# Level products of a recurrence placed behind the scores and value products of a turn

**Profile.** One profiled execution on the slowest core, in us unless ns is written; L12 is line 12 of the kernel. 1 busy time (PEld: TensorE's weight loads), 2 busy tenths in 40 slices (PEclk: granted clock), 3 DMA queues, 4 the chain that ended last, 5 costly groups with the idle time before them and its releaser, 6 DMA issues.

```text
span 1220.4 us, 30115 instructions
## 1 busy us (share of the span) xinstructions
PE 1197.9 (98%) x12037; PEld 1118.1 (92%) x12037; DVE 882.0 (72%) x1660; ACT 582.0 (48%) x1086; POOL 102.5 (8%) x248
## 2 busy tenths in 40 slices
PE   9999999999999999999999999999999999999998
PEld 8999999999999999997666666599999999999998
DVE  6889848847959899746675676645789748838944
ACT  6354424524534344527776766634254425414534
POOL 1000000000013000001312522123000000000000
PEclk9999999999999999999999999999999999999999
DMA  8133333223334454366999997623133333233322
GB/s 213 52 87 104 113 95 101 87 90 104 96 98 156 127 134 104 105 242 205 326 347 371 360 363 249 227 89 86 53 99 102 103 95 105 87 107 83 96 79 74
DMA packets 195634, 177.39 MB, mean 145 GB/s; under 512 B 11921, under 2 KB 157874, under 8 KB 195250
## 3 DMA queue, kind: packets, MB, share of 16 engines
q1 hardware_dynamic: 194338, 171.93, 44.8%
q0 software_dynamic: 1104, 3.67, 0.9%
q10 hardware_dynamic: 64, 0.02, 0.0%
HBM read 164.42 MB, written 11.16 MB: 144 GB/s over the span
## 4 chain that ended last, share of the span: by engine, by line
PE 87%; DVE 5%; issue 3%; ACT 2%; SPq 2%; DMA 1%; POOL 0%; ACTq 0%; DVEq 0%
PE ps L2405 37%; PE ps L2267 33%; PE ps L1076 3%; PE ps L1161 2%; PE ps L2497 2%; SPq L672 2%; PE ps L1176 1%; PE ps L834 1%; PE ps L1001 1%; PE ps L1021 1%; PE ps L1041 1%; PE ps L2513 0%; DMA w_raw<-in_w_in_mix 0%; DMA gain_rows<-in_norm_final 0%; PE ps L982 0%
## 5 line engine op out<-in xcount | busy, mean ns | idle before, releaser
L2405 PE MATMUL ps<-b_lo,z_hi 128*128 128x272 f32 x1232 | 357.8, 290 | 0.0
L2405 PE MATMUL ps<-b_hi,z_lo 128*128 128x272 f32 x1008 | 290.6, 288 | 0.0
L2405 PE MATMUL ps<-b_hi,z_hi 128*128 128x272 f32 x1008 | 290.2, 288 | 0.0
L2405 PEld LDWEIGHTS ps<-b_lo,z_hi 128*128 128x128 f32 x1232 | 231.2, 188 | 0.0
L2405 PEld LDWEIGHTS ps<-b_hi,z_hi 128*128 128x128 f32 x1008 | 190.1, 189 | 0.0
L2405 PEld LDWEIGHTS ps<-b_hi,z_lo 128*128 128x128 f32 x1008 | 189.8, 188 | 0.0
L2562 ACT ACTIVATE w_hi<-w_raw 128x1536 fp32r<-128x1536 f32 (+2 forms) x48 | 74.7, 1556 | 161.8 <-PE ps L2267 161.8
L2267 PE MATMUL ps<-g_hi,w_hi 128*128 128x272 f32 x704 | 148.0, 289 | 0.3 <-DVE g_lo L2906 0.3
L2267 PE MATMUL ps<-g_lo,w_hi 128*128 128x272 f32 x704 | 147.6, 288 | 0.0
L2267 PE MATMUL ps<-g_hi,w_lo 128*128 128x272 f32 x704 | 146.7, 287 | 0.0
L3038 DVE SCALAR_TENSOR_TENSOR xT<-ps,xT 128x544 f32<-128x544 f32 x70 | 47.4, 718 | 97.9 <-PE ps L2267 97.9
(11 more groups left out here) (443 smaller groups left out, 2437.9 us busy)
## 6 DMA issues: line engine op xcount, KB each, us to landing
w_raw<-in_ffn_w_in SPq DMA_DIRECT2D x87, 512.0 KB, 5.0
d_keys<-in_cache_k SPq DMA_DIRECT2D x128, 256.0 KB, 5.6
d_values<-in_cache_v SPq DMA_DIRECT2D x124, 256.0 KB, 6.4
w_raw<-in_ffn_w_out SPq DMA_DIRECT2D x48, 384.0 KB, 3.6
w_raw<-in_w_in_mix SPq DMA_DIRECT2D x28, 512.0 KB, 4.8
w_raw<-in_ffn_w_out SPq DMA_DIRECT2D x16, 256.0 KB, 2.9
w_raw<-in_w_out_mix SPq DMA_DIRECT2D x8, 512.0 KB, 5.8
x_scratch<-xT SPq DMA_DIRECT2D x1, 2176.0 KB, 7.8
```

The costliest lines, as they stand in the source:

```text
L2405: mm = pe.matmul(bank(out), w[j][:, a, k * P:(k + 1) * P], x, start=(k == 0 and n_pass == 0 and not more), stop=(k == KB - 1 and n_pass == ...
```

**Starting point.**

| what | value |
|---|---|
| measured time, median of 3 | 1223.08 us (1221.3 to 1223.83) |
| span of the profiled execution | 1220.4 us |
| TensorE (PE) busy | 1197.9 us, 98% |
| VectorE (DVE) busy | 882.0 us, 72% |
| ScalarE (ACT) busy | 582.0 us, 48% |
| chain that ended last | PE 87%, DVE 5%, issue 3%, ACT 2% |
| level products (L834) in the chain | not among the lines named |
| granted TensorE clock | 9 (full) in all 40 slices |

**Reference program.**

```python
# recurrence (HGRN2), per head, chunks of the prompt
a_cum = cumsum(logf)
scores[t, s] = sum_d q[t, d] * k[s, d] * exp(a_cum[t, d] - a_cum[s, d])   # s <= t
o = scores @ v + (q * exp(a_cum)) @ s_prev
s_new = exp(a_last) * s_prev + (k * exp(a_last - a_cum)).T @ v
# cached attention of the new tokens, 8 sequences, 8 heads of 64
s_past = q @ k_past.T + cq + suffix
p = softmax([s_past, s_new]); o = p_past @ v_past + p_new @ v
```

**Modification.** The call that issues a turn's level products moves from the head of TensorE's turn to behind the turn's scores and value products. Nothing changes in the other engines' programs, in the waits or in what is computed.

```diff
         def mix_tensor(pe, gated_product):
             pe.wait_ge(drained, 2 * P_MIX_OUT - 1)
             for x in range(TURNS):
-                levels_tensor(pe, x)
                 keys_tensor(pe, x)
                 if x == 0:
                     pe.wait_ge(drained, 2 * P_MIX_OUT)
                     pe.wait_ge(gates_done, 2 * H_HG + 1)
                 if x != 3:
                     rows_tensor(pe, x)
                 products_tensor(pe, x)
+                levels_tensor(pe, x)
                 if x == 3:
                     rows_tensor(pe, x)
                 late_rows_tensor(pe, x)
```

**Outcome.** Run time went up by 1.5%.

| kernel | median | runs | ratio to before (95% interval) |
|---|---|---|---|
| before | 1221.51 us | 5, 1221.13 to 1223.83 | |
| the change | 1240.79 us | 5, 1237.53 to 1244.03 | 1.0154 (1.0139 to 1.0169) |

What follows compares the result with a forecast made beforehand. The prediction took the tensor engine to set the pace in the merged run. Minus 1 us of gain plus 2 us of VectorE cost made about one us slower: 1224.0 us, range 1219.0 to 1228.5.

Steps and rivals of the forecast that it cites:

- TensorE sets the pace: Merged run, about 555 to 665 us: tensor engine busy 18 to 20 us of each 20, vector engine 11 to 16.
- The gain: Before level products: 13.0 us of issue time, mostly moving to key transposes and a later group; at most 1 to 2 us saved.
- The cost on VectorE: VectorE gets level products about 1.9 us later in the turn, shifting all its later work; 1 to 4 us, less slack.
- the states of a head: Where VectorE was waiting, these come about 0.8 to 1.3 us later; four heads and eight state turns could show some.
- The turn that it took its price from: VectorE woken at 583.50, head's states ended at 587.1; the tensor engine waited 0.42 us for them at 587.44.
- the slack of other turns: In other turns, slack takes back an unstated part of the 1 to 4 us delay from VectorE's later work.
- The other side of the bet: Before level products: 13.0 us of issue time were hidden waits, half or more covered; about 1217 us; faster overall 0.27.

**Why the prediction was wrong.**

**The main cause.** The level products (one head's products of queries and keys, a group in each turn) came later in TensorE's turn while VectorE's program kept its level work near the head of its own turn, so VectorE waited for them (36.4 us instead of 19.2) while steps whose results other engines needed stood in order behind that wait. The costliest were the row maxima of the cached attention: ScalarE's exponential waited for them (21.8 us instead of 9.4), its key copies stood behind the exponential, and TensorE stalled 10.1 us instead of 1.0 us for those copies. Runs show this: with TensorE's program unchanged and VectorE's level work moved back behind the maxima, state and decode work, the kernel took 1224.44 us, 2.5 us over the kernel before instead of 19. With only the maxima put ahead of the level work it took 1228.81 us, 6.7 us over. The same reordering of maxima in the old kernel gained nothing (1.6 us slower).

**What bounds the kernel.** That TensorE sets the pace was right for the kernel before. After the change it did so no longer: it idled 21.4 us up to its last level product, against 6.8.

**The gain.** The prediction held that 13.0 us of issue time in front of the level products (idle time for which the profile names no cause) would move to other groups, with 1 to 2 us saved. 2.4 us are left there, and only 2.6 of the 10.6 us reappear in front of key transposes, whose issue time on the weight loads rose from 4.2 to 6.8 us (555 to 690 us). Over all groups the issue time on weight loads fell from 28.3 to 18.2 us, so most of what went did not come back elsewhere. On the matmul side the waits listed as issue add up to 5.3 us before and 0.9 us after, and those for other engines to 2.4 and 20 us. What the shorter issue time was worth no run separates; it is drowned in the loss.

**The cost on VectorE: right engine, wrong path, and a term five to nineteen times too small.** The step that failed is the cost on VectorE. The prediction said that "all its later work of the turn shifts", then followed one consumer of that work, the states of a head, and gave 1 to 4 us; the measured loss was 19 us. The path that it priced was real and small: TensorE waited 1.3 us once for head states. VectorE's order, level work first and then masks, maxima, biases and new values, stood in the program; following each of them to its reader would have led to the exponential, which the trace of the kernel before already shows waiting 9.4 us for the shift (the step behind the row maxima).

The turn that it took its price from was also misread. It had VectorE woken by level products at 583.50 us. The trace shows VectorE busy with the new tokens' states until then; the wait in front of those was for another product of TensorE (L955), and the level products of 582.36 us had been done since 582.82:

```profile
582.47 1.12 DVE L1686 SCALAR_TENSOR_TENSOR s_states<-s_states,s_totals,ps 128x128 f32<-128x128 f32 x4 [2.10 <-PE ps L955]
583.50 0.44 DVE L1613 TENSOR_TENSOR h_q<-h_q,mix_projT 128x256 f32<-128x256 f32 x1
```

**Slack.** The prediction let the slack of other turns take delays back. But the delay runs around a loop: level products, maxima, exponential, key copies, key transposes, and then the next level products. In the kernel before, the level products of turn 13 stood at its head and the transposes that need its copies done at the head of turn 15, two turns later. After, 5.5 us lie between the start of these level products (600.79) and the end of the key copies (606.26), and TensorE had less than 3 us of work to put there; it stalled for 2.64 us. VectorE, busy for 70% of this stretch, has no slack for what stands behind a wait at the head of its turn.

**The clock was left out.** TensorE's busy time over the whole execution grew by 4.9 us for the same matmuls; the other 15.0 of the 19.9 us between the two profiles are time without work. After the 2.64 us stall that ended at 606.31, the windows of the kernel after show the granted clock at 0.50, which is 1.2 of 2.4 GHz, for three us:

```profile
606.00:607.00 1.00, 0.69 (x18) 0.69 (x19) 0.33 (x3) 0.82 (x4) 0.00 (x0) 0.94 1.05 377
607.00:608.00 1.00, 1.00 (x16) 0.68 (x17) 0.00 (x0) 1.00 (x5) 0.00 (x0) 0.50 0.98 344
608.00:609.00 1.00, 1.00 (x12) 0.44 (x8) 0.00 (x0) 0.98 (x3) 0.00 (x0) 0.50 1.03 395
609.00:610.00 1.00, 1.00 (x39) 0.69 (x31) 0.00 (x0) 0.63 (x3) 0.00 (x0) 0.50 1.05 404
```

The Trainium skill, page "TensorE: Matmul & The Clock Gate", section "Part 1: The HAM clock gate (the "warmup" mystery)", says that the array runs at half rate by default and that activity releases it. The trace agrees as to the release: the granted clock was back at 1.00 from 611 us, while TensorE was busy without a break. What the default is, no run here shows. The five executions of the change spread with the mean clock: 1237.53 us at a mean clock of 0.997, 1244.03 us at 0.990. The clock's share of the 19 us can't be given exactly. With matmuls that nobody reads put into the stalls, 9.2 us in all, the clock stayed at 1.00 up to the last level product and that stretch was 2.6 us shorter than with the change alone, but the whole kernel took 1244.58 us. Keeping the clock up in this way gained nothing. Where VectorE's row maxima were put ahead of its level work, the clock was 1.00 in the whole stretch and 6.7 us of loss stayed, so stalls cost time without it. In the trace of the change the spells at half clock come after stalls; that the clock followed from them, and was not the first cause, is the likely reading, and no run tested it apart.

**The other side of the bet.** The strongest way named to be wrong, that the issue time hid waits which the products would cover (1217 us), did not occur: the kernel became slower.

**What stays open.** Two mixed orders, with level products late only in the seven turns with maxima and late only in the others, cost 11.2 and 10.3 us. Both brought a wait of their own in front of level products (5.2 and 4.2 us), so they give no shares by turn. Of the last 2.5 us, with VectorE's level work moved back too, the cause isn't shown; in its profiled run, which took 1226.4 us, TensorE was busy 1.6 us more than before and without work 2.1 us more.

**What to carry to other kernels.**

When a producer's instruction moves later in its turn, list everything that stands behind the consumer's wait in the consumer's program, and follow each item to its own reader. The cost is not that of the moved value but of whatever queues behind the wait for it. Move both sides together, or the wait lands on work that had its inputs all along. The Trainium skill, page "PSUM — Partial Sum Buffer", section "Engine vs sequencer instructions", states that the queues of ScalarE, VectorE and GpSimdE are strictly first in, first out; the trace agrees: in the kernel after, row maxima whose scores had been ready since the turn before began at 602.54 us, behind the level work that VectorE could only start at 601.39.

**What the runs showed of the hardware.**

A stall of TensorE of under 3 us was enough to be followed by a spell at half clock: with the change, idle for 2.64 us up to 606.31 us, then 0.50 for three us. But the length of the stall before it does not decide. With the change, a stall of 1.55 us was followed by such a spell (the stall, and the clock at 583 us):

```profile
581.25 0.61 PE L943 MATMUL ps<-ident,mix_projT 128*32 128x128 f32 x4 [1.55 <-DVE mix_tmp L1713]
583.00:584.00 1.00, 1.00 (x12) 0.58 (x8) 0.87 (x6) 0.97 (x3) 0.06 (x1) 0.50 0.77 238
```

With the row maxima put ahead of the level work the same matmuls waited the same 1.55 us, and the clock was 1.00 from 555 us to the last level product. With the level products late only outside the turns with maxima, a stall of 2.53 us was followed by no fall:

```profile
632.20 0.71 PE L1076 MATMUL ps<-ident,d_keys 64*128 64x64 f32 x16 [2.53 <-ACT d_keysT L1417]
632.00:636.00 4.00, 3.80 (x93) 2.87 (x97) 1.97 (x11) 3.42 (x12) 0.00 (x0) 1.00 0.88 319
```

In the same run two stalls of 0.71 and 0.72 us, at 666 and 667 us, were followed by one (0.50 from 669 us). What else the fall depends on, these runs don't show. Nor did the loss follow the clock. In the profiled run with VectorE's level work late the clock averaged 0.96 up to the last level product, and the span was 3.7 us over that of the kernel before; with only the maxima put ahead it was 1.00, and the span was 5.6 us over:

```profile
555.00:671.30 116.30, 107.64 (x2280) 77.48 (x2277) 77.91 (x329) 79.84 (x223) 26.21 (x82) 0.96 0.90 316
555.00:673.10 118.10, 104.41 (x2285) 76.14 (x2283) 78.22 (x330) 80.42 (x223) 26.76 (x83) 1.00 0.91 316
```
